# Moving the compression product of a hybrid decoder layer into the doubling of its delta rule, in sixteen pieces

## The edit

The compression product leaves its place behind the sample tile. It is cut into sixteen pieces (eight for the keys, eight for the values), each a half unit of the weight ring with 512 KB of weights, split in high and low parts like the others. Its input rows are gathered into contiguous buffers `cmp_hi` and `cmp_lo` (per piece 322 columns for two of the 16 row offsets), and PE multiplies three passes, 24 matmuls of 322 columns per piece. The pieces stand in 16 of the 28 steps of the doubling, between `first_product(m+1)` and `second_product(m)`. The gelus (`hidden`) stand on ACT in steps 11 and 26. DVE makes the masks two steps ahead, and the result of the second product has two buffers in place of three, since two banks now hold the compression's sums.

```diff
+PIECES = 16
+XW = 324
+PIECE_AT = {m: p for p, m in enumerate((1, 2, 4, 5, 6, 8, 9, 10, 14, 15, 17, 18, 20, 21, 23, 24))}
...
 SP
-            e.wait_ge(units, PROJ_ALL)
-            e.wait_ge(gates_mm, 1)
-            e.dma_start(S_smp, A["state_gdn"]).then_inc(st_in, 16)
+            def piece(m):
+                k, r = m // 8, m % 8
+                src = A["w1c"][4 * k:4 * k + 4, :, 256 * r:256 * r + 256].rearrange("u p n -> p u n")
+                h = H_CMP + m
+                e.wait_ge(w_lo, h - SLOTS + 1)
+                e.dma_start(raw[h % SLOTS].rearrange("p (u n) -> p u n", u=4), src).then_inc(w_ready[h % SLOTS], 16)
+            for m in range(SLOTS):
+                piece(m)
+            e.wait_ge(tails, 1 + N_A)
+            e.dma_start(O["tail_a"], tail_a).then_inc(tails_out, 16)
+            e.dma_start(O["tail_g"], tail_g).then_inc(tails_out, 16)
...
+            e.wait_ge(units, PROJ_ALL)
+            cached_rows(0)
+            e.wait_ge(nh_mul, len(HEADS))
+            e.dma_start(pe_t, A["pe_t"][:, :, 0:CB]).then_inc(c_in[0], 16)
+            for m in range(SLOTS, 12):
+                piece(m)
+            e.wait_ge(c_lo, 8)
+            cached_rows(1)
+            for m in range(12, PIECES):
+                piece(m)
+            e.wait_ge(units, U_OUT)
+            e.dma_start(S_smp, A["state_gdn"]).then_inc(st_in, 16)
             e.wait_ge(g_dve, GDS.end(1))
             e.wait_ge(g_pe, GPS.end(1))
             e.wait_ge(g_act, GCS.end(1))
             e.dma_start(O["gdn_sp"], W["S"]).then_inc(gdn_stored, 16)
             e.dma_start(O["gdn_ss"], S_smp).then_inc(gdn_stored, 16)
-            e.wait_ge(gdn_stored, 64)
-            e.dma_start(w2, A["w2c"]).then_inc(c_in, 16)
-            for u in range(8):
...
+            e.dma_start(w2, A["w2c"]).then_inc(w2_in, 16)
+            e.dma_start(flip, A["flip"]).then_inc(w2_in, 16)
...
 PE
             def second_product(m):
-                if m >= 3:
-                    e.wait_ge(l_x, m - 2)
-                b = 2 + 2 * (m % 3)
+                if m >= 2:
+                    e.wait_ge(l_x, m - 1)
+                b = 2 + 2 * (m % 2)
...
+            def piece(m):
+                k, r, h = m // 8, m % 8, H_CMP + m
+                e.wait_ge(w_lo, h + 1)
+                e.wait_ge(c_lo, m + 1)
+                if m == 8:
+                    e.wait_ge(c_act, 1)
+                for q in range(2):
+                    for hc in range(2):
+                        for jh in range(2):
...
+                            for n, (w, x) in enumerate(((wh, xh), (wh, xl), (wl, xh))):
+                                done = mm(bank(6 + hc, XW - 2), w, x, first and n == 0, last and n == 2)
...
             for m in range(len(LEVELS)):
                 if m + 1 < len(LEVELS):
                     first_product(m + 1)
+                if m in PIECE_AT:
+                    piece(PIECE_AT[m])
                 second_product(m)
...
             e.wait_ge(g_dve, GDS.end(1))
-            for k in range(2):
-                e.wait_ge((c_in, cv_in)[k], 16 * (18, 17)[k])
...
+            e.wait_ge(w2_in, 32)
             e.wait_ge(c_act, 1)
 ACT
+            def piece_split(p):
+                split(0, H_CMP + p)
+                for cols, src in cmp_rows(p // 8, p % 8):
+                    last = e.activation(chi[:, p % 2, :, cols], src, ACT.Copy)
+                last.then_inc(c_hi, 1)
...
+            piece_split(0)
+            piece_split(1)
             for m in range(len(LEVELS)):
...
                 e.activation(W[T1[m % 2]], bank(m % 2), ACT.Copy).then_inc(l_t1c, 1)
+                if m + 2 in PIECE_AT and PIECE_AT[m + 2] >= 2:
+                    if PIECE_AT[m + 2] == 8:
+                        e.wait_ge(c_in[1], 16 * 16)
+                    piece_split(PIECE_AT[m + 2])
+                if m == 11:
+                    hidden(0)
+                if m == 26:
+                    hidden(1)
+                    ln_exp()
...
-            e.wait_ge(units, U_CMP + 1)
-            e.wait_ge(gdn_stored, 64)
+            e.wait_ge(g_pe, GPS.end(1))
+            e.wait_ge(g_dve, GDS.end(1))
             src = bass.AP(table_dram.tensor, 0, [[1, P], [TAB, QH], [1, 512]])
             e.dma_start(bfull, src).then_inc(bf_in, 16)
 DVE
             masked(0)
+            masked(1)
...
+            piece_split(0)
+            piece_split(1)
             for m in range(len(LEVELS)):
-                if m + 1 < len(LEVELS):
-                    masked(m + 1)
+                if m + 2 < len(LEVELS):
+                    masked(m + 2)
                 e.wait_ge(l_t2, m + 1)
...
                 e.tensor_tensor(x, x, y, ALU.add).then_inc(l_x, 1)
+                if m + 2 in PIECE_AT and PIECE_AT[m + 2] >= 2:
...
+                    piece_split(PIECE_AT[m + 2])
```

More of the change, by code:

```diff
@@ L66 @@
 HALF_K = KC // 2
-H_OUT = 2 * PROJ_ALL
+H_CMP = 2 * PROJ_ALL
+H_OUT = 2 * U_OUT
 H_UP = H_OUT + 2 * KC
-R_CMP = [(2 * PROJ_ALL - s + SLOTS - 1) // SLOTS for s in range(SLOTS)]
-R_UP = 8 // SLOTS
+PIECES = 16
+XW = 324
+PIECE_AT = {m: p for p, m in enumerate((1, 2, 4, 5, 6, 8, 9, 10, 14, 15, 17, 18, 20, 21, 23, 24))}
 ROW3, SEG3 = 2 + TP + NB * (2 + TS), 2 + TS
@@ L682, in second_product @@
                 last.then_inc(l_t2, 1)
+            def piece(m):
[7 more added lines that the diff above has]
+                        for jh in range(2):
+                            i = 2 * (2 * hc + jh) + q
+                            wh, wl = (w[h % 2][:, P * i:P * i + P] for w in (whi, wlo))
+                            xh, xl = (x[:, h % 2, q, jh:jh + XW - 2] for x in (chi, clo))
+                            first, last = r == 0 and q == 0 and jh == 0, r == 7 and q == 1 and jh == 1
+                            for n, (w, x) in enumerate(((wh, xh), (wh, xl), (wl, xh))):
+                                done = mm(bank(6 + hc, XW - 2), w, x, first and n == 0, last and n == 2)
+                done.then_inc(units if h % 2 else used, 1)
             first_product(0)
@@ L715, in _ @@
                     e.wait_ge(q_oc, t)
+                else:
+                    e.wait_ge(c_act, 2)
                 for h in range(GH):
-                    mm(out(5, h, P), heads("S")[:, h], heads(of("qeg", t))[:, h], True, False)
+                    mm(out(5, h, P), heads("S")[:, h], qeg(t, P)[:, h], True, False)
                     mm(out(5, h, P), heads("vnew")[:, h], heads(of("qk", t))[:, h], False, True)
@@ L1028, in group_norm, with split @@
                     e.activation(xhi[:, GROUPS[g][1] + k], tn[k % 4], ACT.Copy).then_inc(n_hi, 1)
-            def split(i, h, extra=0, first=False, n=hw):
-                e.wait_ge(w_ready[h % SLOTS], 16 * i + 16 * (h // SLOTS + 1 + extra))
+            def split(i, h, first=False, n=hw):
+                e.wait_ge(w_ready[h % SLOTS], 16 * i + 16 * (h // SLOTS + 1))
                 if not first:
                     u = 2 * i + h // 2
-                    e.wait_ge(units if h % 2 else used, u + 8 if h % 2 and extra else u)
+                    e.wait_ge(units if h % 2 else used, u)
                 e.activation(whi[h % 2][:, 0:n], raw[h % SLOTS][:, 0:n], ACT.Copy).then_inc(w_hi, 1)
@@ L1144, in _, with hidden @@
                 e.activation(W[EG[t % 2]], bank(4 * (t % 2)), ACT.Exp).then_inc(r_exp, 1)
+            def piece_split(p):
[3 more added lines that the diff above has]
+                last.then_inc(c_hi, 1)
+            def hidden(k):
+                e.wait_ge(units, U_CMP + 4 * (k + 1))
+                for hc in range(2):
+                    x, pe = bank(6 + hc, 320), pebs[:, 2 * k + hc:2 * k + hc + 1]
+                    link(e.activation(pe, bank(6 + hc, 1, P, 320), ACT.Copy))
+                    e.activation(hid[:, k, hc, 0:G * NCP].rearrange("p (g c) -> p g c", g=G),
+                                 x[:, 256:320].rearrange("p (g c) -> p g c", g=G)[:, :, 0:NCP], ACT.Gelu_apprx_tanh, bias=pe)
+                    last = e.activation(hid[:, k, hc, G * NCP:NCOL].rearrange("p (s c) -> p s c", s=16),
+                                        x[:, 0:256].rearrange("p (s c) -> p s c", s=16)[:, :, 0:NCS], ACT.Gelu_apprx_tanh, bias=pe)
+                last.then_inc(c_act, 1)
+            e.wait_ge(tails_out, 32)
+            e.wait_ge(proj_evac, PROJ_ALL)
+            e.wait_ge(c_in[0], 16 * 17)
+            piece_split(0)
+            piece_split(1)
             for m in range(len(LEVELS)):
@@ L1339, in split_unit @@
             def split_unit(i, h, tiles=(HALF_K, HALF_K)):
-                split(i, h, R_UP, n=P * tiles[0])
-                split(i, h + 1, R_UP, n=P * tiles[1])
+                split(i, h, n=P * tiles[0])
+                split(i, h + 1, n=P * tiles[1])
             def up(i, part, first, last):
@@ L1673, in _ @@
             e.wait_ge(g_act, GCS.end(1))
+            e.wait_ge(gdn_stored, 32)
             for i in range(4):
```

140 lines of the change are left out of this document (67 added, 73 removed).

## The computation

```python
def compress_blocks(rows, pe, w1, w2):            # once for keys (k=0), once for values (k=1)
    nc = (L - 32) // 16 + 1                       # 31 blocks of the prompt, 15 of each sample
    idx = 16 * arange(nc)[:, None] + arange(32)[None, :]
    blk = rows[:, idx] + pe[:, None, :]           # 32 rows of 128 -> one vector of 4096
    return gelu(blk @ w1) @ w2                    # w1: 4096 x 256, w2: 256 x 128
```

## The kernel as it stood

| | us |
|---|---|
| median of three runs | 3348.1 |
| the profiled execution | 3346.79 |
| its span, on which all times below count from 0 | 3345.0 |
| PE busy | 3068.4 |
| DVE busy | 1278.9 |
| ACT busy | 742.0 |
| mean granted TensorE clock (1 is 2.4 GHz, 0.5 is 1.2 GHz) | 0.929 |

### Its profile

One profiled execution on the slowest core, in us unless ns is written; L12 is line 12 of the kernel. 1 busy time (PEld: TensorE's weight loads), 2 busy tenths in 40 slices (PEclk: granted clock), 3 DMA queues, 4 the chain that ended last, 5 costly groups with the idle time before them and its releaser, 6 DMA issues.

```text
span 3345.0 us, 53894 instructions
## 1 busy us (share of the span) xinstructions
PE 3068.4 (92%) x22233; PEld 2907.8 (87%) x22233; DVE 1278.9 (38%) x2017; ACT 742.0 (22%) x1097; POOL 154.0 (5%) x329
## 2 busy tenths in 40 slices
PE   7999999866779788666999999999999999999999
PEld 7999999766745566446999999999999999999999
DVE  5345232332210054333234453355533454344542
ACT  3122232310200133113232222122212222122221
POOL 3000000000000000000110000000000000000000
PEclk9999999887769778558999999999999999999999
DMA  5232222200141100002332222322233222232223
GB/s 205 86 101 88 80 83 82 98 1 1 27 149 39 51 1 1 26 25 83 108 101 92 88 80 84 99 83 88 76 91 97 88 88 77 86 101 86 86 78 127
DMA packets 97076, 261.77 MB, mean 78 GB/s; under 512 B 12338, under 2 KB 33618, under 8 KB 94722
## 3 DMA queue, kind: packets, MB, share of 16 engines
q1 hardware_dynamic: 92786, 243.91, 23.1%
q10 hardware_dynamic: 4032, 15.11, 1.3%
q0 software_dynamic: 144, 1.11, 0.1%
HBM read 247.78 MB, written 16.50 MB: 79 GB/s over the span
## 4 chain that ended last, share of the span: by engine, by line
PE 71%; DVE 5%; ACT 2%; issue 1%; DMA 0%; SPq 0%; DVEq 0%; ACTq 0%; PEldq 0%
PE ps L530 70%; PE ps L534 1%; DVE arena L1578 1%; DVE x_lo L1798 0%; DVE arena L1705 0%; DVE arena L1703 0%; DVE arena L1733 0%; DVE arena L1737 0%; DVE arena L1732 0%; DVE arena L1735 0%; DVE arena L1757 0%; ACT arena L1257 0%; ACT arena L1295 0%; DVE x_whole L1385 0%; DMA out_tail_g<-arena 0%
## 5 line engine op out<-in xcount | busy, mean ns | idle before, releaser
L530 PE MATMUL ps<-x_hi,w_hi 128*128 128x256 f32 (+1 forms) x4896 | 1020.8, 290 | 38.1 <-DVE w_lo L1394 28.1
L530 PE MATMUL ps<-x_hi,w_lo 128*128 128x256 f32 (+1 forms) x4896 | 1015.7, 289 | 0.0
L530 PE MATMUL ps<-x_lo,w_hi 128*128 128x256 f32 (+1 forms) x4896 | 1013.5, 288 | 0.0
L1394 DVE TENSOR_TENSOR w_lo<-w_whole,w_hi 128x1024 fp32r<-128x1024 f32 (+2 forms) x434 | 491.0, 1132 | 1316.5 <-ACT w_hi L1037 1307.3
L530 PEld LDWEIGHTS ps<-x_hi,w_hi 128*128 128x128 f32 x4896 | 794.2, 189 | 44.6 <-DVE w_lo L1394 18.6
L530 PEld LDWEIGHTS ps<-x_lo,w_hi 128*128 128x128 f32 x4896 | 792.7, 190 | 0.0
L530 PEld LDWEIGHTS ps<-x_hi,w_lo 128*128 128x128 f32 x4896 | 787.5, 188 | 0.0
L1037 ACT ACTIVATE w_hi<-w_whole 128x1024 fp32r<-128x1024 f32 (+2 forms) x434 | 425.3, 980 | 1604.6 <-PE ps L530 1603.0
L530 PE MATMUL ps<-arena 128*128 128x128 f32 (+17 forms) x2920 | 636.0, 381 | 146.6 <-DVE arena L1578 54.2
L530 PEld LDWEIGHTS ps<-arena 128*128 128x128 f32 (+6 forms) x2920 | 481.8, 235 | 280.2 <-issue 113.5
L530 PE MATMUL ps<-act_lo,w_hi 128*128 128x256 f32 (+1 forms) x1408 | 290.2, 287 | 0.0
(11 more groups left out here) (191 smaller groups left out, 1136.1 us busy)
## 6 DMA issues: line engine op xcount, KB each, us to landing
w_whole<-in_w_up SPq DMA_DIRECT2D x176, 512.0 KB, 3.7
w_whole<-in_w_proj SPq DMA_DIRECT2D x96, 512.0 KB, 3.7
w_whole<-in_w_dn SPq DMA_DIRECT2D x64, 384.0 KB, 3.1
w_whole<-in_w_dn SPq DMA_DIRECT2D x64, 320.0 KB, 2.9
w_whole<-in_w_o SPq DMA_DIRECT2D x32, 512.0 KB, 3.8
arena<-in_w1c SPq DMA_DIRECT2D x8, 1024.0 KB, 5.1
arena<-in_cache_kt SPq DMA_DIRECT2D x48, 128.0 KB, 2.5
arena<-in_x_t SPq DMA_DIRECT2D x4, 1088.0 KB, 10.6
```

The source lines that it names most:

```text
L530: return e.matmul(out, lhsT, rhs, start=start, stop=stop, skip_group_check=True)
L1394: e.tensor_tensor(wlo[h % 2][:, 0:n], raw[h % SLOTS][:, 0:n], whi_f[h % 2][:, 0:n], ALU.subtract).then_inc(w_lo, 1)
```

## Measured

Faster: a run takes 4.7% less time than it did.

The changed kernel takes **3190.98 us** (median of 4 runs, 3190.34 to 3192.17), the kernel before took 3349.51 us in the same comparison (4 runs, 3345.74 to 3351.83). The ratio is 0.9528, 95% interval 0.9512 to 0.9545. The prediction was 3198 us, in a range of 3184 to 3240. The profiled execution took 3190.34 us with a span of 3188.5, which is 156.5 us less than before.

The account below looks back on a forecast made before the run. The prediction took the path of doubling, with PE stopping 1.92 us per step for late masks, and PE-only compression as the bound; −149.7 to PE's restart, −0.4 and +1.5 took 3346.8 to 3198 us, range 3184 to 3240.

Parts of the forecast that it names:

- The pieces: In the doubling, 16 added compression pieces of 24 matmuls cost PE 3.56 us each, 57.0 us in all.
- The stops: In the doubling, PE waits where a split stands between add and mask: six times 1.85 us, 11.1 us.
- ACT in step 26: Late in the doubling, gelus and a table load stand before ACT's last copy and delay PE by 1.6 us.
- PE's stream: The doubling's own PE work from 692.0 us, without the stops of 1.92 us per step: 74.5 us.
- Scan and tile: The scan and sample tile after the doubling stay untouched at 114.5 us and end at 951.4.
- The wait behind the tile: After the sample tile, PE waits 10 us for `w2`, behind the stores and beside the bias table.
- The upper end that I had set: For the wait after the sample tile: `w2` landing with the last of 4.7 MB, evenly shared, some 14 us.
- After that: After PE's restart behind the sample tile: −0.4 us around the first product, +1.5 us for a colder start.
- the late masks: Rival in the doubling: each of 27 steps keeps its 1.92 us wait, 3239 us in all; chance 0.07.
- The clock that falls in the doubling all the same: Rival: PE's clock still falls in the doubling, 3263 us if throughout, 3231 if in half the steps; chance 0.14.
- The ring: Rival in the doubling: load, ACT, DVE and PE follow one another for every piece, 3350 to 3360 us; chance 0.04.

Follow-up runs that it names:

- bias later: The changed kernel with ACT holding the bias table's load back until the second weights and the flip matrix have landed: 3194.55 us, ratio 0.9541.
- the masks alone: The kernel before with its masks made two steps ahead and the compression left where it was: 3264.0 us, ratio 0.9751.
- the kernel with the late masks: The changed kernel with its masks made one step ahead again, the pieces staying in the doubling: 3313.69 us, ratio 0.9896.

## Afterwards

### Why the prediction was right, and where its terms were off

- **The pieces.** Predicted 3.56 us each, 57.0 in all; the trace has 3.64, and the difference of the two doublings agrees with 16 of them and the stops. Counting columns by the feed-forward rows held.
- **The stops.** Predicted six of 1.85 us, 11.1; there are six of 1.7, 10.2. Moving the split took five of them away, so their cause, a split between add and mask, is shown. The split's four low-part operations and the weights take 2.93 us by their rows, 2.87 predicted; since on DVE the next instruction starts about 0.1 us before the one ahead of it ends (688.65, where the one ahead runs from 687.51 for 1.22), the pitch of two splits is 2.49. That the stop came out so near is partly luck: its working took the split 0.4 us too long and PE's own step 0.3 us too long (2.94, measured 2.68), and the two nearly cancel.
- **ACT in step 26.** Predicted 1.6 us, measured 1.43.
- **PE's stream.** Predicted 74.5 us from 692.0; between 693.2 and the end of the last add, 832.5, 68.8 are left when pieces, stops, ACT's wait and the add (0.7) are taken off. (The start is 1.2 us late because DVE's masks began at 686.02 and not at 683.81, while the two splits took 5.0 us and not 5.7.) I had taken the 2.94 us of an isolated step, which is counted to the end of its last matmul; without stops the next one starts before that (700.37 us, where the 24 records end at 697.78 + 2.84 = 700.62), and a step takes 2.68. So the doubling ended at 832.5 and not at 836.9.
- **Scan and tile.** Said to be untouched, 114.5 us; 116.2, at a clock of 0.63 in place of 0.66.
- **The wait behind the tile.** This is the term that was wrong by most but for PE's stream: 10 us taken, 14.2 measured. I chose the meeting of the bias table with a load of `w1c` as the nearest row, where the load hardly suffered. The upper end that I had set, 14, met the number, but not by its working, in which an even share lets `w2` land with the last byte of the table. `w2` landed at 961.9; from 948.7 to 961.95 SP's queue moved 2.68 MB and ACT's 1.59, and the table landed only at 967.2. PE then waited 0.9 us more for `flip`, which the sum left out. The Trainium skill (DMA: Bandwidth & Descriptors, Issuing engines are not separate DMA queues) says that transfers which different engines issue end up on the same 16 DMA engines and interleave there; the traces agree with it, as `w2` takes 12.3 us beside the bias table and 7.5 without it. One thing differs between the two meetings: in the earlier one the load was issued into an otherwise free SP queue, here `w2` stood behind a store of 2 MB that was itself slowed from 7.6 to 11.4 us. Whether that is the reason no run shows.
- **After that.** Predicted +1.1 us to the transposes of V; they start 17.12 us after the first product with `w2` in place of 16.04, +1.1.
- **The attention.** Not in the sum. The 7.0 us that came there make the forecast of 3198 into 3191; the other errors (−2.6 us at the tile's end, +4.2 in the wait, and −2.3 from PE's first product to the first bias add, 38.4 us where the sum had 40.7) nearly cancel, which is luck. That the change earned the 7 us is not shown: it touches no instruction there, and the table has a kernel that contains the whole change and took as long there as before (bias later, 397.9), and one with the masks alone that took hardly longer than after (391.6).

Of the rivals, the late masks did not happen: six waits for a mask, where 27 were the rival's. The clock that falls in the doubling all the same did not happen either, 0.98; it does in the kernel with the late masks, 0.79. The ring never ran in series: in all the doubling ACT waited 1.3 us for cached rows, and PE not at all for weights.

### What to carry to other kernels

Where PE stops for a short time in every step of a loop, look first at what stands between the two operations on the other engine that PE waits for: one mask made a step earlier was worth 84 us, some 49 of them waits and the rest PE's own time at a higher clock. Work put into such a stage does not fill the stops by itself: here it brought splits that lengthened them, and with the stops gone it cost its full time. When a long transfer moves, list what else is issued in the same microsecond on any queue, and put the small loads that somebody waits for ahead of the meeting or into memory that is free earlier. A gain of a few microseconds ahead of a stage with a changing clock should be read at the marker where it was made, since the total can hide it.

### What was not expected of the hardware

The cost of the clock: the same doubling with pieces took 133.4 us of PE at six stops and 178.0 us at a stop of 1.9 or 4.4 us in nearly every step. And two transfers of 2 MB in the same stretch, a store on SP's queue (with 1.4 MB of loads behind it) and a load on ACT's, slowed each other: together the store took 11.4 us and the bias table 18.4; one after the other 7.6 and 7.9, so that in sequence both were done after some 17 us, hardly sooner than the 18.4, but the first was done earlier.
